# Gated recurrence transposed, with one chunk of 128 tokens

## The edit

The gate's first product runs as eight matmuls of 32 columns, kc modulo 4 choosing one of four column tiles of PE; the weights of the second product are repeated for the four partial sums. q and k are projected transposed, as Q2 already is (32 matmuls of 128 moving columns in place of 8 of 512). The gate is transposed too (key dimension on partitions), so its running sum is a VectorE scan along the tokens (event SC) in place of the float32 triangular products; the ScalarE exponentials of it are the new event EX. DB multiplies by them and writes qz and kTg straight from the projection's bank; D and E are gone, and a new event KT transposes k back for the state update. The tile is one chunk of 128 tokens, with the decays taken relative to token 63, so that U and the state part of O have half as many matmuls; SA rescales the state. The order of the events is new.

```diff
-        seq = [("A", i), ("XA", i + 1), ("QK", i), ("C", i), ("KV", j), ("V", i), ("U", j), ("U2", j), ("R", i), ("XB", i + 1),
-               ("F", j), ("RA", i), ("D", i), ("RB", i), ("K2", i), ("DB", i), ("O", j), ("Q2", i), ("OR", j), ("T", i + 1),
-               ("OB", j), ("V2", i), ("E", i)]
+        seq = [("A", i), ("XA", i + 1), ("QK", i), ("C", i), ("KV", j), ("SC", i), ("EX", i), ("V", i), ("U", j), ("U2", j),
+               ("O", j), ("XB", i + 1), ("DB", i), ("SA", i), ("R", i), ("RA", i), ("OR", j), ("K2", i), ("RB", i), ("KT", i),
+               ("F", i), ("OB", j), ("Q2", i), ("T", i + 1), ("V2", i)]
...
                 for kc in range(8):
-                    ins = pe.matmul(bank[b][0:16, 0:nt], lhsT=win(kc, 0, 16), rhs=hT[o % 2][:, kc, 0:nt],
-                                    start=kc == 0, stop=kc == 7, skip_group_check=True)
+                    j = kc % 4
+                    ins = pe.matmul(bank[b][32 * j:32 * j + 32, 0:nt], lhsT=win(kc, 0, 32), rhs=hT[o % 2][:, kc, 0:nt],
+                                    start=kc < 4, stop=kc >= 4, skip_group_check=True)
                 full(ins, b)
-            elif kind == "Q2":
-
+            elif kind in ("Q2", "QK"):
                 nt = ntok(o)
...
-                    pe.wait_ge(S["pprep"], 1)
-                full(pe.matmul(bank[b][0:nt, 0:256], lhsT=agT[o % 2][0:17, 0:nt], rhs=wg_aug[0:17, 0:256],
-                               start=True, stop=True, skip_group_check=True), b)
-            elif kind == "D":
+                for p in range(2):
+                    ins = pe.matmul(bank[b][:, p * nt:(p + 1) * nt], lhsT=wg4[:, p * 128:(p + 1) * 128], rhs=agT[o % 2][:, 0:nt],
+                                    start=True, stop=True, skip_group_check=True)
+                full(ins, b)
+            elif kind == "KT":
                 nt = ntok(o)
-                if o == 0:
-                    for nm in ("triLE_s", "triGT_s", "ind_s", "triLE", "triGT", "ind"):
-                        pe.wait_ge(S["c%d" % CIDX[nm]], CWAIT[nm])
-                tle, tgt = (C["triLE_s"], C["triGT_s"]) if o == 0 else (C["triLE"], C["triGT"])
-                pe.wait_ge(S["L"], o + 1)
-                pe.matmul(bank[b][0:nt, 0:256], lhsT=tle[0:nt, 0:nt], rhs=L[0:nt, :], start=True, stop=True,
-                          skip_group_check=True)
-                full(pe.matmul(bank[b][0:nt, 256:512], lhsT=tgt[0:nt, 0:nt], rhs=L[0:nt, :], start=True, stop=True,
-                               skip_group_check=True), b)
-            elif kind == "E":
-                nt = ntok(o)
-                ind = C["ind_s"] if o == 0 else C["ind"]
-                ni = 4 if o == 0 else 2
-                pe.wait_ge(S["qkh"], o + 1)
+                freed(pe, ("QK", o))
                 for p in range(2):
-                    pe.transpose(bkb[b][:, p, 0:nt], q_[0:nt, p * 128:(p + 1) * 128], ident[0:nt, 0:nt])
-                    pe.transpose(bkb[b][:, 2 + p, 0:nt], k_[0:nt, p * 128:(p + 1) * 128], ident[0:nt, 0:nt])
-                for p in range(2):
-                    ins = pe.matmul(bank[b][:, 256 + p * ni:256 + (p + 1) * ni], lhsT=L[0:nt, p * 128:(p + 1) * 128],
-                                    rhs=ind[0:nt, 0:ni], start=True, stop=True, skip_group_check=True)
+                    ins = pe.transpose(bkb[b][0:nt, p, :], kTg[:, p, 0:nt], ident[:, :])
...
+                for p in range(2):
+                    ins = pe.matmul(bank[b][:, p * 256:(p + 1) * 256], lhsT=k_[:, p * 128:(p + 1) * 128],
+                                    rhs=vg[o % 2][:, p * 256:(p + 1) * 256], start=True, stop=True, skip_group_check=True)
                 full(ins, b)
             elif kind == "F":
                 nt = ntok(o)
-                pe.wait_ge(S["eD"], o + 1)
-                for h in range(4):
-                    ins = pe.matmul(bank[b][0:nt, h * 128:h * 128 + nt], lhsT=kTg[:, h // 2, 0:nt], rhs=qz[:, h, 0:nt],
+                freed(pe, ("QK", o))
+                for p in range(2):
+                    ins = pe.matmul(bank[b][0:nt, p * 256:(p + 1) * 256].rearrange("p (a n) -> p a n", a=2)[:, :, 0:nt],
+                                    lhsT=kTg[:, p, 0:nt], rhs=qz[:, 2 * p:2 * p + 2, 0:nt],
                                     start=True, stop=True, skip_group_check=True)
...
                 else:
-                    for c_ in range(2):
-                        for h in range(4):
-                            ins = pe.matmul(bank[b][64 * c_:64 * c_ + 64, h * 128:(h + 1) * 128],
-                                            lhsT=qz[:, h, 64 * c_:64 * c_ + 64],
-                                            rhs=Sbf[(2 * (o - 1) + c_) % 4][:, h // 2, :],
-                                            start=False, stop=c_ == 1, skip_group_check=True)
+                    for h in range(4):
...
                 act.activation(out=st[0:nt, 1:2], in_=st[0:nt, 2:3], func=AF.Exp,
                                scale=-0.5)._wait_ge(S["ln"], o + 1).then_inc(S["rs"], 1)
             elif kind == "A":
-                if o < 2:
-                    act.wait_ge(S["pprep"], 1)
-                else:
+                if o >= 2:
                     done(act, ("C", o - 2))
-                act.copy(out=agT[o % 2][0:16, 0:nt], in_=bank[b][0:16, 0:nt])._wait_ge(gfull[b], c + 1).then_inc(gfree[b], 1)
+                act.copy(out=agT[o % 2][:, 0:nt], in_=bank[b][:, 0:nt])._wait_ge(gfull[b], c + 1).then_inc(gfree[b], 1)
...
             elif kind == "C":
                 if o >= 1:
-                    done(act, ("E", o - 1))
-                act.activation(out=L[0:nt, :], in_=bank[b][0:nt, 0:256], func=AF.Exp,
-                               scale=-1.0)._wait_ge(gfull[b], c + 1).then_inc(gfree[b], 1)
-                act.activation(out=L[0:nt, :], in_=L[0:nt, :], func=AF.Ln,
-                               bias=c_one[0:nt, 0:1])._wait_ge(gfree[b], c + 1).then_inc(S["L"], 1)
+                    act.wait_ge(S["cum"], o)
+                act.wait_ge(gfull[b], c + 1)
+                for p in range(2):
+                    ins = act.activation(out=L[:, p * nt:(p + 1) * nt], in_=bank[b][:, p * nt:(p + 1) * nt], func=AF.Exp,
+                                         bias=nbg[:, p:p + 1], scale=-1.0)
+                ins.then_inc(gfree[b], 1)
+                act.activation(out=L[:, 0:2 * nt], in_=L[:, 0:2 * nt], func=AF.Ln,
+                               bias=c_one[:, 0:1])._wait_ge(gfree[b], c + 1).then_inc(S["L"], 1)
+            elif kind == "EX":
+                if o == 2:
+                    freed(act, ("U", 0))
+                    freed(act, ("U2", 0))
+                if o >= 3:
+                    act.wait_ge(S["Sb"], o - 2)
+                if o >= 1:
+                    freed(act, ("QK", o - 1))
+                src = cum if o == 0 else cc
+                act.wait_ge(S["cc"], o + 1)
+                act.activation(out=e2[:, 0:2 * nt], in_=src[:, 0:2 * nt], func=AF.Exp, scale=1.0 / 16)
+                act.activation(out=e1[o % 2][:, 0:2 * nt], in_=src[:, 0:2 * nt], func=AF.Exp, scale=-1.0 / 16)
+                act.activation(out=ebm[o % 2][:, :], in_=tok(cum, o)[:, :, 63], func=AF.Exp, scale=-1.0 / 16).then_inc(S["ex"], 1)
...
-            elif kind == "D":
-                if o >= 1:
-                    freed(act, ("QK", o - 1))
-                act.activation(out=ebx[0:nt, 0:2, :].rearrange("p a n -> p (a n)"), in_=bank[b][0:nt, :],
-                               func=AF.Exp)._wait_ge(gfull[b], c + 1)
-                act.activation(out=ebx[0:nt, 2, :], in_=bank[b][0:nt, 0:256], func=AF.Exp, scale=-1.0).then_inc(gfree[b], 1)
-            elif kind == "E":
-                ni = 4 if o == 0 else 2
-                if o >= 3:
-                    act.wait_ge(S["SU"], suc(o - 2))
-                if o == 3:
-                    freed(act, ("U", 0))
-                    freed(act, ("U2", 0))
-                act.activation(out=ebL[o % 3][:, 0:2 * ni], in_=bank[b][:, 256:256 + 2 * ni],
-                               func=AF.Exp)._wait_ge(S["eD"], o + 1).then_inc(gfree[b], 1)
...
+            elif kind == "SC":
+                if o == 0:
+                    dve.wait_ge(S["c%d" % CIDX["scm"]], CWAIT["scm"])
+                else:
+                    dve.wait_ge(S["ex"], o)
+                m0 = 256 if o == 0 else 0
+                dve.tensor_tensor_scan(cum[:, 0:2 * nt], C["scm"][:, m0:m0 + 2 * nt], L[:, 0:2 * nt], 0.0, ALU.mult,
+                                       ALU.add)._wait_ge(S["L"], o + 1).then_inc(S["cum"], 1)
+                dve.wait_ge(S["cum"], o + 1)
+                if o == 0:
+                    dve.sem_inc(S["cc"], 1)
+                else:
+                    dve.tensor_tensor(tok(cc, o), tok(cum, o), bcast(tok(cum, o)[:, :, 63], 128), ALU.subtract).then_inc(S["cc"], 1)
             elif kind == "DB":
-                if o >= 1:
-                    done(dve, ("E", o - 1))
-                if o >= 2:
-                    done(dve, ("U", o - 1))
```

(227 more changed lines are left out.)

39 lines of the change are left out of this document (20 added, 19 removed).

## The computation

```python
def gla_chunk(S, q, k, v, g):
    b = jnp.cumsum(g, axis=2)
    ...
    A = jnp.einsum('bhtd,bhsd,bhtsd->bhts', q, k, decay)
    o = jnp.einsum('bhts,bhsv->bhtv', A, v) + jnp.einsum('bhtd,bhdv->bhtv', q * jnp.exp(b), S)
    bL = b[:, :, -1]
    S_new = jnp.exp(bL)[..., None] * S + jnp.einsum('bhsd,bhsv->bhdv', k * jnp.exp(bL[:, :, None, :] - b), v)
    return S_new, o
...
    h = rms(x, g_pre_mix)
    z = h @ w_in
    q_g, k_g, v_g, r_g, a_g, q_d, k_d, v_d = jnp.split(z, SPLITS, axis=-1)
    gate = jax.nn.log_sigmoid((a_g @ w_gate_up + b_gate).astype(jnp.float32)) / GLA_TAU
    qg = q_g.reshape(B, T, GLA_HEADS, GLA_DK).astype(jnp.float32) * (GLA_DK ** -0.5)
    ...
    S_new, o_g = gla_scan(S0.astype(jnp.float32), qg, kg, vg, gg)
    o_g = rms(o_g, g_gla_out) * jax.nn.silu(rg)
```

## Where the time went without the edit

| what | value |
|---|---|
| median of 3 runs | 2225.51 us (2222.12 to 2577.82) |
| span of the profiled execution | 2224.2 us (slowest core; the cores 2210.3 to 2224.2) |
| PE (TensorE) busy over the span | 2097.1 us, 94% |
| ACT (ScalarE) busy | 1184.3 us, 53% |
| DVE (VectorE) busy | 1017.3 us, 46% |
| POOL (GpSimd) busy | 213.2 us, 10% |
| front stage, about | 40 to 545 us of the span |
| per tile, L1381, DVE: gated product of O, from PSUM | 0.69 us |
| per tile, L1269 and L1270, DVE: products of q and k with the decays | 0.42 us, 0.41 us |
| per tile, L1083, ACT: copy of V out of PSUM | 0.59 us |

### Its profile

How to read it: one execution, slowest core, us unless ns; L and a number is a source line. 1 busy time by engine, 2 the same in 40 slices (tenths; PEclk the granted TensorE clock), 3 DMA queues, 4 the chain that set the end, 5 groups by cost and what they waited for, 6 DMA issues and landing times.

```text
span 2224.2 us, 45438 instructions; the slowest of 8 cores (2210.3 to 2224.2 us)
## 1 busy us (share of the span) xinstructions
PE 2097.1 (94%) x16801; PEld 1133.7 (51%) x16801; DVE 1017.3 (46%) x1959; ACT 1184.3 (53%) x2217; POOL 213.2 (10%) x297
## 2 busy tenths in 40 slices
PE   3999999999899999999897789999999999999998
PEld 1565665665556656656454434444444444444444
DVE  2555555555556665664645343333333333333332
ACT  2566666565788889878687622323232323233222
POOL 2222222222101111110000000000000000000000
PEclk8999999999999999999899889999999999999999
DMA  9522222221535556542274742312131223121301
GB/s 283 144 86 82 96 89 88 87 96 63 96 91 106 96 115 115 105 94 62 72 162 102 147 104 63 86 48 86 48 86 48 85 48 86 48 86 48 81 22 58
DMA packets 139141, 200.58 MB, mean 90 GB/s; under 512 B 77281, under 2 KB 98098, under 8 KB 138034
## 3 DMA queue, kind: packets, MB, share of 16 engines
q1 hardware_dynamic: 98082, 162.02, 23.6%
q0 software_dynamic: 40848, 35.66, 11.7%
HBM read 164.28 MB, written 60.49 MB: 101 GB/s over the span
## 4 chain that ended last, share of the span: by engine, by line
PE 86%; DMA 5%; DVE 3%; ACT 2%; issue 2%; SPq 1%; POOL 0%; DVEq 0%; ACTq 0%; POOLq 0%
PE ps L984 21%; PE ps L971 20%; PE ps L756 13%; PE ps L958 10%; PE ps L1002 6%; PE ps L873 5%; PE ps L747 3%; DMA s_wst<-win 2%; ACT s_PT L1031 1%; PE ps L907 1%; PE ps L736 1%; PE ps L1007 1%; PE ps L774 1%; DMA s_fT<-s_fxn 1%; DMA s_oc<-gsc 1%
## 5 line engine op out<-in xcount | busy, mean ns | idle before, releaser
L1031 ACT ACTIVATE s_PT<-ps,s_k_btab 128x1024 bf16<-128x1024 f32 (+1 forms) x544 | 568.1, 1086 | 122.5 <-PE ps L1002 98.8
L971 PE MATMUL ps<-s_fT,s_Wup 128*128 128x512 bf16 (+1 forms) x2304 | 456.9, 360 | 3.2 <-ACT s_rst L1187 1.4
L984 PE MATMUL ps<-s_Wdn,s_upT 128*128 128x512 bf16 (+1 forms) x2112 | 457.3, 379 | 0.0
L958 PE MATMUL ps<-s_KV,s_PT 128*128 128x130 bf16 x4224 | 340.6, 224 | 21.9 <-DVE s_accS L1482 18.0
L756 PE MATMUL ps<-s_Win,s_hT 128*128 128x512 bf16 (+1 forms) x1320 | 320.2, 386 | 16.9 <-POOL s_Win L1591 16.9
L971 PEld LDWEIGHTS ps<-s_fT,s_Wup 128*128 128x128 bf16 x2304 | 209.6, 98 | 247.4 <-issue 7.5
L984 PEld LDWEIGHTS ps<-s_Wdn,s_upT 128*128 128x128 bf16 (+1 forms) x2112 | 207.3, 98 | 248.2
L958 PEld LDWEIGHTS ps<-s_KV,s_PT 128*128 128x128 bf16 x4224 | 251.2, 99 | 127.1 <-issue 121.6
L1187 ACT ACTIVATE s_rst<-ps 128x512 f32<-128x512 f32 (+1 forms) x288 | 158.6, 555 | 294.4 <-PE ps L971 290.2
L1538 DVE TENSOR_TENSOR s_upT<-s_rst 128x512 bf16<-128x512 f32 (+1 forms) x288 | 182.8, 640 | 251.7 <-ACT s_rst L1187 250.7
L1002 PE MATMUL ps<-s_qT,s_KV 64*128 64x256 bf16 (+1 forms) x2176 | 214.9, 276 | 16.7 <-ACT s_PT L1031 14.2
(11 more groups left out here) (181 smaller groups left out, 1909.0 us busy)
## 6 DMA issues: line engine op xcount, KB each, us to landing
s_xin<-xp SPq DMA_DIRECT2D x32, 512.0 KB, 3.3
s_x1r<-x1s SPq DMA_DIRECT2D x32, 512.0 KB, 5.2
s_xres<-x1s SPq DMA_DIRECT2D x32, 512.0 KB, 5.0
yp<-s_yf SPq DMA_DIRECT2D x32, 512.0 KB, 2.9
s_wst<-win SPq DMA_DIRECT2D x5, 2048.0 KB, 24.1
s_xre<-xp SPq DMA_DIRECT2D x19, 512.0 KB, 3.9
x1s<-s_xre SPq DMA_DIRECT2D x19, 512.0 KB, 3.4
kp<-s_kf SPq DMA_DIRECT2D x32, 256.0 KB, 2.7
```

The source lines that it names most:

```text
L958: ins = pe.matmul(bank[6 + qt][:, s * VW:(s + 1) * VW], lhsT=pt[:, s, q0:q0 + 128], rhs=Vat(h, 2 * m + t), start=m == 0 and t == 0 and s == 0,
L971: ins = pe.matmul(bank[b][:, 0:ntk], lhsT=Wup[:, kc, c_ * 128:(c_ + 1) * 128], rhs=fT[gp % 2][:, kc, 0:ntk], start=kc == 0, stop=kc == 7, ...
L984: ins = pe.matmul(bank[b][0:nt, :], lhsT=upT[:, c_, kk * 128:kk * 128 + nt], rhs=Wdn[c_ // 8][:, c_ % 8, n * 512:(n + 1) * 512], start=c_ ...
L1031: act.activation(out=PT[n % NPT][:, :, 0:w], in_=ps[:, 2 + 2 * sl:4 + 2 * sl, 0:w], func=AF.Exp, bias=C["btab"][:, bi:bi + 1])._wait_ge(S[ ...
```

## Forecast, written ahead of the run

The prediction took TensorE to bound the front stage before, then a wait at KT to lengthen the tile from 14.8 to 15.2 us: about 10 us more over 31 tiles, hence 2234 us, range 2185 to 2270.

## Measured

New time over old: 1.0167, so slower.

The changed kernel took 2266.71 us (median of 5 runs) against 2224.66 us (median of 5). Two of its five runs (about 2525 us) and one of the kernel before (2577.82 us) fell in a slow state of the chip and are left out of the ratio (the other three of the changed kernel have the median 2261.0 us). The ratio is 1.0167, 95% interval 1.0149 to 1.0184: 1.7% slower, or 37 us of 2225.

The account below looks back on a forecast made before the run.

Parts of the forecast that it names:

- TensorE bounds the front before, and about 2.2 us of its work goes: Front stage: TensorE is busy for all 100 us shown, and the change removes 2.2 us of its roughly 14.8 us a tile.
- 12.6 us and 70 us in all: Front stage: tile period and total gain if TensorE stayed the bound, which the prediction did not expect.
- The gain turns into a wait at KT: Front stage, each tile: TensorE reaches KT at about 8.4 us, DB ends at about 10.9, so it waits 2.5 us.
- scan and subtraction: Front stage, chain before DB: the gate's running sum and the subtraction after it, estimated at 0.9 us from like shapes.
- the gate's logarithm: Front stage, chain before DB: ready about 3.9 us after the end of V2, against 4.8 before the change.
- V's copy: Front stage, chain before DB: the copy of V ahead of the four squares, estimated at 0.6 us.
- KT, F, Q2, T and V2 take 4.3 us behind the wait: Front stage, end of each tile: 4.3 us of work after DB, making the period 15.2 us against 14.8.
- Its own 10 us: Front stage: the forecast loss over 31 tiles, about 10 us more than before.
- Later stages don't change: Stages after the front: no change in time.

## Review

### Why the prediction was wrong

The main cause of the measured outcome: the change takes over 2 us of work a tile from TensorE, but makes it wait 2.14 us a tile for a VectorE product that stands behind two others in program order, which eats the gain; and the idle time makes the granted clock fall to its half level (1.2 GHz) after most of the waits, which is the loss. With the wait filled by nine matmuls of 512 columns and nothing else altered, the kernel took 0.9997 of the time before (0.9972 to 1.0022), where the changed kernel takes 1.0167. With VectorE's product moved ahead of the other two it took 2150.66 us in its one run, against 2226.53 us before.

1. *TensorE bounds the front before, and about 2.2 us of its work goes.* Right. With the wait removed by order alone the tile period is 12.59 us against 14.95, a saving of 2.36 us; the prediction said 12.6 us and 70 us in all, and that kernel was 76 us faster than the one before. That the 12.6 us came out so exactly is in part luck: the tile before was put at 14.8 us and takes 14.95, the saving was put at 2.2 us, and the two errors cancel. The gate's first product in four column tiles costs 306.26 - 306.03 = 0.23 us, and 303.83 - 303.28 = 0.55 us before. The Trainium skill ("TensorEngine Tiling (Array Packing)", "Key Properties") says that tiles of the array are independent and can load weights and multiply in parallel; the trace agrees, with these 0.23 us against 0.55 for eight matmuls of 128 moving columns each.
2. *The gain turns into a wait at KT, since DB runs behind the squares, the gated product and XB.* Right, and nearly in size: 2.5 us were forecast and 2.14 measured. With only XB (1.27 us) put behind DB the wait was 0.94 us and the kernel took 2183.82 us, so the order of VectorE's program makes it. The single guesses erred both ways: scan and subtraction were put at 0.9 us and take 1.2 (309.63 to 310.85); against that the gate's logarithm is ready 3.6 us after V2 (309.09 + 0.51 - 306.03) and not 3.9, and V's copy holds up the squares for 0.46 us (311.67 to 312.13) and not 0.6.
3. *KT, F, Q2, T and V2 take 4.3 us behind the wait, so the period is 15.2 us.* This is the step that failed, by the term of 4.3 us, which was put at the full clock throughout. It holds nearly when the clock stays there: KT to the next A is then 321.04 - 316.54 = 4.50 us, and the period is 15.0 us. After most waits the same work takes 306.03 - 299.89 = 6.14 us and the period 16.65 us. In the mean it is 16.20 us. Over about 31 tiles, 31 x (16.20 - 14.95) = 39 us, against 37 us measured. Of this 31 x (15.0 - 14.95), less than 2 us, is the wait against the saved work, and the rest is the clock. The prediction left no room for a clock that answers to the wait, so it forecast 10 us where it was 37. Its own 10 us rest on too short a tile before: 31 x (15.2 - 14.8) is 12 us, and with the measured 14.95 in place of 14.8 it would be 8.
4. *Later stages don't change.* Held: of the 41.0 us by which the two profiled spans differ, 35.6 had arisen when attention began, and TensorE in the MLP is busy at full clock in both. The other 5.4 us lie within the spread of the cores: compared core by core, the time from the start of attention to the end differs by -12 to +12 us, 0.2 us in the mean.

The Trainium skill ("TensorE: Matmul & The Clock Gate", "Part 1: The HAM clock gate") describes a gate that lets the array run at 1.2 or 2.4 GHz according to how busy it has been. By that rule a kernel that leaves TensorE idle for part of each tile can lose speed on the work that remains; the trace agrees, with 0.92 granted over 100 us of the changed kernel and 1.00 in the kernel with the filled wait.

### What to carry to other kernels

When a change takes work off the engine that bounds a stage, lay the new dependency chain of one iteration along the program order of every engine, and look at what stands ahead of the product that the bound engine waits for: one line of order was worth 5% here. A wait on TensorE can cost twice, once for itself and once for the clock of the matmuls behind it: 2.14 us of wait cost 1.2 us more per tile, while 0.94 us of wait cost nothing more. To tell the two apart, fill the wait with dummy matmuls and see whether the time falls.

### What was not expected of the hardware

A wait of 2.14 us in every tile of 15 us was enough for the granted clock to fall, and not after every wait: periods of 16.65 and 15.0 us both occur, and the mean of 16.20 us over 15 periods makes 11 of them the long ones: (16.20 - 15.0) x 15 / 1.65. With a wait of 0.94 us in 13.8 us the granted clock was 1.00 on all eight cores over the 200 us read. The kind of matmuls did not bring it down: with nine more put into the wait the granted clock was 1.00, and so it was with the wait removed by order. Where between these two waits the fall begins was not tried.
